# Two transformer blocks on one Trainium2 core: sigmoids and products moved ahead of a split, and a norm's sum of squares moved from VectorE to TensorE

## The chip, the cores and the metric

The kernel runs on one core of a Trainium2 chip. A core has a matrix engine (TensorE, PE in the profile, with its weight loads as PEld), three engines for elementwise work (VectorE or DVE, ScalarE or ACT, GpSimd or POOL), an engine that only issues transfers here (SyncE or SP), and DMA queues. The engines run their own instruction streams in order and wait for each other on semaphores. Matmul results go to PSUM, which has eight banks of 128 x 512 floats here; everything else lies in SBUF or in the device's main memory. The metric is the device time of one execution, in microseconds (us).

## The reference

Two blocks of a model follow each other on a sequence of 1024 tokens of 1024 features. The first joins a gated recurrence and a windowed attention and ends with a gated feed-forward layer; the change doesn't touch it. The second block reads (a `rms_norm` divides by the root of the mean square over the features and multiplies by a gain):

```
h = rms_norm(x, mix_pre_g);  z = h @ w_in
gate_pool = sigmoid(z[..., OFF_GP:OFF_GF]);  gate_fox = sigmoid(z[..., OFF_GF:])
y_pool = pool_mixer(u_pool, pool_w, pool_scale) @ w_pool_br
y_fox  = fox_attention(q, k, v, log_f) @ w_fox_br
merged = gate_pool * y_pool + gate_fox * y_fox
x = x + rms_norm(merged @ w_mix_out, mix_post_g)
h = rms_norm(x, xa_pre_g)
x = x + rms_norm(mem_attention(h, rms_norm(mem, mem_g), w_xq, w_xkv, w_xo), xa_post_g)
h = rms_norm(x, ffn_pre_g)
x = x + rms_norm(conv_ffn(h, w_up, conv_w, conv_b, w_down), ffn_post_g)
```

Two places matter here: the two gated branches (`merged`), and the pair of norms `xa_post_g` and `ffn_pre_g` around the sum after the memory attention. Everything is in single precision.

## The kernel before

All activations are kept with features on the 128 partitions and tokens along the free axis: `XT` holds 8 slices of 128 features by 1024 tokens. A single-precision product is made from three matmuls. Weights and inputs are each split into a high part (rounded by a copy to the type fp32r) and a low part (the value less its high part), and high x high, high x low and low x high are added up in PSUM. For the weights GpSimd makes both parts, from what SyncE has loaded into `raw`, into three slots `wh`, `wl`; for the activations ScalarE makes the high part (`UH`) and VectorE the low one (`UL`). GpSimd starts on a slot when a semaphore says that TensorE is done with what lay there.

The work is a list of stages (Second, Branches, Chain, FFN and so on), each with a method for every engine. What an engine does is written out by hand in these methods, and it does it in that order. A stage that `follows` needs no barrier: its instructions stand right behind those of the stage before, and semaphores alone hold them.

*Branches* makes `merged` in 16 tiles: tile n is for the half i = n // 8 of the output features, the branch pos = n // 4 % 2 (0 pool, 1 attention) and the group f = n % 4 of 128 features. A tile is 4 k-slices of 3 x 2 matmuls (two halves of 512 tokens), into the PSUM pair f (`Branches.tile`, matmuls on L2313). ScalarE loads the 16 gates from main memory (`load`, into four buffers that take turns) and makes their sigmoids; VectorE multiplies a tile by its gate (L2368 for pos 0; L2370 and an addition, L2372, for pos 1) and signals `free`, for which the next tile in the same PSUM pair waits (tile n waits for `free(n - 3)`, the product of tile n - 4). Tiles 0 to 3 use the pooling's features, `UH[:, 0:4]`, which are split long before. Tiles 4 to 7 use the attention's output, `UH[:, 4:8]`, whose parts are made here: `high` on ScalarE (L2342) from the two transfers into `aHf` and `aLf`, `low` on VectorE (L2358). In front of the loads stand the gates' first four; the transfers of the attention's output are issued behind them.

*Chain* does the mixing product, two norms, the memory attention and its output product. Its last part is the `joined` norm, a `HalfNorm` with two phases on each half h of the tokens (512 each). Phase 0 normalizes the output product (`post`) and adds it to `XT`, slice by slice, in `renew`: a scaling (L687) and an addition (L692). Phase 1 normalizes the sum (`split`): its high and low parts (L740, L755) are what the second feed-forward layer multiplies. Each phase needs the sum of squares over all 1024 features: ScalarE squares slice k into one of two buffers (`square`, L598). Then there are two ways. Either VectorE adds up the eight buffers (`accumulate`, L658 for the first two, L661 for the others) and TensorE adds over the partitions with one matmul by a matrix of ones (`add_up`, L665). Or TensorE does both, with eight matmuls by ones that add up in PSUM (`total`, L592), for the pairs (h, phase) listed in `on_tensor`, which before holds (1, 1) only. Behind the sum ScalarE makes a logarithm (L669) and an exponential (L673), each with a table load, and VectorE goes on with the scale.

TensorE's order at the end of Chain is written out in `Chain.tensor`: the out tiles of the second half (`out_tile(KT + t)`, t = 0 to 7, four k-slices of three matmuls each, on L297), with the sum of the first half's second phase between t = 4 and t = 5. The head of the second feed-forward layer (`FFN.head`, L297 too) stands behind them and waits for each slice's low part.

Of the kernel before, what the change touches and what calls it, by code (L numbers as in the profile page):

```python
# [30 lines left out]
KT = D // P  # L31
# [94 lines left out]
def program(nc, a, out):  # L126
# [20 lines left out]
    with ExitStack() as ctx:  # L147
# [28 lines left out]
        ones = sb("ones", [P, P])  # L176
# [357 lines left out]
        class HalfNorm:  # L534
# [13 lines left out]
            def __init__(self, phases, banks, y=None, residual=None, store=False, on_tensor=()):  # L548
                self.on_tensor, self.totals = on_tensor, counter("pooling_full", (KT - 1) * len(on_tensor))
                self.phases, self.banks, self.y, self.residual, self.store = phases, banks, y, residual, store  # L550
# [30 lines left out]
            def beside(self, pe, h, slot, k):  # L581

                if (h, slot, k) == (0, 0, 5 if self.on_tensor else 2):
                    self.add_up(pe, 1, 0)
                if self.on_tensor and (h, slot) == (0, 1) and k < 4:
                    self.total(pe, 2 * k)
                    self.total(pe, 2 * k + 1)

            def total(self, pe, k):

                pe.wait_ge(*self.sq[1](KT + k + 1))
                mm = pe.matmul(PS[:, self.banks[1][1], :], ones[:], self.buf(k % 2, 1), start=k == 0, stop=k == KT - 1)  # L592
                mm.then_inc(self.sums[1].sem if k == KT - 1 else self.totals.sem, 1)

            def square(self, act, h, p, k, src):
                if k >= 2:
                    act.wait_ge(*(self.totals(k - 1) if (h, p) in self.on_tensor else self.acc[h](p * (KT - 1) + max(1, k - 2))))
                act.activation(self.buf(k % 2, h), src, ACT.Square).then_inc(self.sq[h].sem, 1)  # L598
# [1675 lines left out]
        class Branches(Stage):  # L2274
# [17 lines left out]
            def tile(self, pe, n):  # L2292
                i, pos, f = n // 8, n // 4 % 2, n % 4
                slot = segments["branches"][1][pos][0]
                if f == 0:
                    pe.wait_ge(w_ready[slot], use("branches", pos, i) + 2)
                if n == 0:
                    pe.wait_ge(*self.second.mx(32))
                    pe.wait_ge(*self.second.lo(4))
                elif n == 4:  # L2300
                    pe.wait_ge(*self.second.lo(8))
                if n == 2:
                    pe.wait_ge(*self.second.pt_act(self.second.even[32]))
                if n == 3:
                    pe.wait_ge(*self.second.pt_dve(self.second.odd[32]))
                    pe.wait_ge(*self.second.o_done(32))
                if n >= 4:
                    pe.wait_ge(*self.free(n - 3))
                H, L = weights(slot, 4)
                for k in range(4):  # L2310
                    for j, (w, u) in enumerate(((H, UH), (H, UL), (L, UH))):
                        for h in range(2):
                            mm = pe.matmul(PS[:, 2 * f + h, :], w[:, k, f * P:(f + 1) * P], u[:, 4 * pos + k, half(h)],  # L2313
                                           start=(k == 0 and j == 0), stop=(k == 3 and j == 2))
                mm.then_inc(self.full.sem, 1)
# [15 lines left out]
            def scalar(self, act):  # L2331
# [7 lines left out]
                def high(k):  # L2339
                    if k % 2 == 0:  # L2340
                        act.wait_ge(*second.turned_loaded[1 + k // 2](16))
                    act.activation(UH[:, 4 + k, :], (aHf, aLf)[k // 2][:, k % 2, :], ACT.Copy).then_inc(second.hi.sem, 1)  # L2342

                for k in range(4):
                    high(k)
                for n in range(16):
                    sigmoid(n)
                    if n >= 1 and n + 3 < 16:
                        self.load(act, n + 3)
# [3 lines left out]
            def vector(self, dve):  # L2353
# [5 lines left out]

                for k in range(4):  # L2360
                    low(k)
                for n in range(16):
                    i, pos, f = n // 8, n // 4 % 2, n % 4
                    x, g = XTf[:, (4 * i + f) * T:(4 * i + f + 1) * T], sc(f * T, T)
# [11 lines left out]
        class Chain(Stage):  # L2376
# [180 lines left out]
            def tensor(self, pe):  # L2557
# [3 lines left out]
                for s in range(19):  # L2561
# [11 lines left out]
                    if s == 4:  # L2573
                        self.mixed.add_up(pe, 1, 1)
                for t in range(3):
                    self.out_tile(pe, KT + t, (3,))
                for t in range(3, KT):
                    self.out_tile(pe, KT + t)
                    if t == 4:
                        self.joined.add_up(pe, 0, 1)  # L2580

# [111 lines left out]
            def vector(self, dve):  # L2693
# [55 lines left out]
                for s in range(19):  # L2749
# [37 lines left out]
                    for k in {16: (0, 1), 17: (2,), 18: (3, 4, 5)}.get(s, ()):  # L2787
                        joined.renew(dve, 0, (k,))

                joined.accumulate(dve, 1, 0, 1)  # L2790
                joined.renew(dve, 0, (6, 7))
                for t in (2, 3):
# [8 lines left out]
        class TurnOut(Stage):  # L2801
# [35 lines left out]
            def store(self, sp):  # L2837
# [3 lines left out]
                for j in range(4):  # L2841
# [12 lines left out]
        joined = HalfNorm([("post", "xa_post_g_2"), ("split", "ffn_pre_g_2")], ((6, 4), (5, 7)), y=Chain.product, residual=lambda k, h: XT[:, k, half(h)],  # L2854
                          store=True, on_tensor=((1, 1),))
        branches.then = Chain("chain", branches, mixed, joined)
# [137 lines left out]
```

## Time and profile before

| | |
|---|---|
| three timed runs | 2920.51, 2921.78 (median), 2922.21 us |
| the profiled execution, its own time | 2927.9 us |
| its span | 2926.0 us |
| TensorE busy | 2823.0 us, 96% of the span |
| weight loads busy | 2307.3 us, 79% |
| VectorE busy | 1270.6 us, 43% |
| GpSimd busy | 970.0 us, 33% |
| ScalarE busy | 795.1 us, 27% |
| mean granted clock of TensorE | 0.984 |

The span runs from the first to the last instruction that the profiler recorded. Times in a timeline are microseconds from the span's start. A row of a timeline says when an instruction (or several alike, x2) started, how long it took, its engine, its line in the kernel, what it writes and reads, and in brackets how long the engine had been idle and whose work released it. Matmuls are pipelined: one lasts 0.39 us in the rows, but they start 0.23 us apart. A matmul on plain single-precision data, as those by ones, shows as two rows. Branches starts at 1815 us, the last out tiles of Chain lie between 2129 and 2161 us, and the head of the second feed-forward layer behind them.

### The profile page before, as it was taken

What the parts mean: (1) busy time and instruction counts of PE and PEld (TensorE: products, weight loads), DVE (VectorE), ACT (ScalarE), POOL (GpSimd) and SP (SyncE); (2) the same over time, 40 slices, a digit from 0 to 9 for tenths busy, and PEclk for the clock granted to TensorE, in tenths of its full rate; (3) what the DMA queues carried; (4) which work ended last, traced back from release to release, by engine and by line L of the source; (5) the groups of instructions that cost most, each with busy time, mean ns of one, the idle gap of its engine ahead of it and who ended that gap; (6) DMA issues with size and microseconds to landing.
All of it is one profiled execution on the core that took longest, in us unless ns stands there. A gap on an engine that the chain in (4) does not pass through costs nothing.

```text
span 2926.0 us, 35159 instructions
## 1 busy us (share of the span) xinstructions
PE 2823.0 (96%) x13916; PEld 2307.3 (79%) x13916; DVE 1270.6 (43%) x1788; ACT 795.1 (27%) x1234; POOL 970.0 (33%) x1008
## 2 busy tenths in 40 slices
PE   7999988999999999999999998999979999999998
PEld 6889876888888888878797776777658888888886
DVE  4266636543323223255204343458476343433436
ACT  5254426220001101143113333334452111111114
POOL 3622310743333333324332110364125333333330
PEclk9999999999999999999999999999989999999999
DMA  5423331311111111116543232432012111111103
GB/s 206 157 100 101 101 123 40 119 52 63 43 46 54 43 43 57 35 23 134 131 94 91 80 108 85 169 115 87 29 72 72 56 45 43 43 43 43 66 20 115
DMA packets 156934, 230.59 MB, mean 79 GB/s; under 512 B 5285, under 2 KB 116240, under 8 KB 156824
## 3 DMA queue, kind: packets, MB, share of 16 engines
q1 hardware_dynamic: 110448, 136.85, 16.2%
q10 hardware_dynamic: 46375, 92.24, 9.0%
q8 instruction: 73, 1.20, 0.2%
q14 instruction: 38, 0.30, 0.0%
HBM read 181.33 MB, written 47.74 MB: 78 GB/s over the span
## 4 chain that ended last, share of the span: by engine, by line
PE 84%; DVE 9%; ACT 3%; issue 2%; DMA 1%; ACTq 0%; POOL 0%; DVEq 0%; POOLq 0%
PE PS L906 30%; PE PS L297 22%; PE PS L919 10%; PE PS L1263 4%; PE PS L2313 3%; PE PS L1269 2%; PE PS L933 2%; PE PS L1320 2%; PE PS L1958 2%; PE PS L2028 1%; PE PS L2000 1%; PE PS L2016 1%; DVE SC L661 1%; DVE XT L1089 1%; DVE SC L1051 1%
## 5 line engine op out<-in xcount | busy, mean ns | idle before, releaser
L2942 POOL CAST wh<-raw 128x512 fp32r<-128x512 f32 (+1 forms) x488 | 336.6, 704 | 1870.4 <-issue 1185.8
L2946 POOL TENSOR_TENSOR wl<-raw,wh 128x512 fp32r<-128x512 f32 (+1 forms) x488 | 659.5, 1363 | 1.3 <-issue 1.3
L297 PE MATMUL PS<-UH,wh 128*128 128x512 f32 x1040 | 426.4, 410 | 10.6 <-DVE UL L2739 3.0
L297 PE MATMUL PS<-UH,wl 128*128 128x512 f32 x1040 | 407.9, 392 | 0.0
L297 PE MATMUL PS<-UL,wh 128*128 128x512 f32 x1040 | 407.7, 392 | 0.0
L906 PE MATMUL PS<-UL,wh 128*128 128x512 f32 x1280 | 394.1, 389 | 0.0
L906 PE MATMUL PS<-UH,wl 128*128 128x512 f32 x1280 | 394.0, 389 | 0.0
L906 PE MATMUL PS<-UH,wh 128*128 128x512 f32 x1280 | 393.9, 389 | 0.0
L906 PEld LDWEIGHTS PS<-UH,wl 128*128 128x128 f32 x1280 | 240.2, 188 | 50.0
L906 PEld LDWEIGHTS PS<-UL,wh 128*128 128x128 f32 x1280 | 240.2, 188 | 49.9
L906 PEld LDWEIGHTS PS<-UH,wh 128*128 128x128 f32 x1280 | 240.2, 188 | 49.8
L1051 DVE SCALAR_TENSOR_TENSOR SC<-PS,prm,SC 128x1023 f32<-128x1023 f32 x66 | 84.6, 1282 | 442.1 <-ACT SC L983 291.0
L297 PEld LDWEIGHTS PS<-UH,wh 128*128 128x128 f32 x1040 | 196.7, 189 | 72.7 <-issue 19.5
L1089 DVE TENSOR_TENSOR XT<-PS,XT 128x1024 f32<-128x1024 f32 x144 | 174.6, 1223 | 174.6 <-PE PS L919 170.6
L297 PEld LDWEIGHTS PS<-UH,wl 128*128 128x128 f32 x1040 | 196.6, 189 | 42.7
L297 PEld LDWEIGHTS PS<-UL,wh 128*128 128x128 f32 x1040 | 196.8, 189 | 42.2 <-issue 4.2
L919 PE MATMUL PS<-aH,wh 128*128 128x512 f32 x576 | 179.5, 393 | 8.6 <-DVE XT L1089 8.6
L919 PE MATMUL PS<-aL,wh 128*128 128x512 f32 x576 | 177.6, 389 | 0.0
L919 PE MATMUL PS<-aH,wl 128*128 128x512 f32 x576 | 177.4, 389 | 0.0
L999 ACT ACTIVATE aH<-SC 128x1024 fp32r<-128x1024 f32 x40 | 42.4, 1061 | 446.8 <-DVE SC L1077 446.8
L919 PEld LDWEIGHTS PS<-aH,wh 128*128 128x128 f32 x576 | 106.7, 188 | 37.3 <-DVE XT L1089 16.2
L919 PEld LDWEIGHTS PS<-aH,wl 128*128 128x128 f32 x576 | 108.1, 188 | 22.7
(341 smaller groups left out, 3995.2 us busy)
## 6 DMA issues: line engine op xcount, KB each, us to landing
raw<-in_w_up SPq DMA_DIRECT2D x33, 1024.0 KB, 7.2
raw<-in_w_in SPq DMA_DIRECT2D x27, 1024.0 KB, 10.7
raw<-in_w_down SPq DMA_DIRECT2D x22, 1024.0 KB, 4.9
raw<-in_w_gate SPq DMA_DIRECT2D x11, 1024.0 KB, 5.3
raw<-in_w_out SPq DMA_DIRECT2D x8, 1024.0 KB, 6.1
xres<-XT ACTq DMA_DIRECT2D x4, 2048.0 KB, 7.3
zgate<-SC ACTq DMA_DIRECT2D x32, 256.0 KB, 2.0
SC<-zgate ACTq DMA_DIRECT2D x16, 512.0 KB, 4.4
```

What stands on the lines that cost most here:

```text
L297: mm = pe.matmul(PS[:, banks[f], :], w[:, k, f * P:(f + 1) * P], u[:, k, half(h)], start=(k == 0 and j == 0), stop=(k == n_k - 1 and j == 2))
L906: mm = pe.matmul(PS[:, 2 * f + h, :], w[:, k, f * P:(f + 1) * P], u[:, k, half(h)], start=(k == 0 and j == 0), stop=(k == KT - 1 and j == 2))
L919: mm = pe.matmul(PS[:, 4 + 2 * (m % 2) + h, :], w[:, k, m * P:(m + 1) * P], u[:, k, half(h)], start=(k == 0 and j == 0), stop=(k == 1 and ...
L933: mm = pe.matmul(PS[:, bank, :], w[:, k, m * P:(m + 1) * P], u[:, k, half(h)], start=(j == 0 and k == 0 and x == 0), stop=(j == 1 and k == ...
L1051: dve.scalar_tensor_tensor(out=o[:, 1:T], in0=ps[:, 0:T - 1], scalar=w1, in1=o[:, 1:T], op0=ALU.mult, op1=ALU.add).then_inc(s1.sem, 1)
L1089: dve.tensor_tensor(XT[:, m, :], pair(2 + m % 2), XT[:, m, :], ALU.add).then_inc(self.y_free.sem, 1)
L1263: mm = pe.matmul(bank, w[:, k, f * P:(f + 1) * P], x[:, k, half(h)], start=(k == 0 and j == 0), stop=(k == KT - 1 and j == 2))
L1269: mm = pe.matmul(out, x[:, k, t * P:(t + 1) * P], w[:, k, c0:c0 + width], start=(k == 0 and j == 0), stop=(what != "kv" and k == KT - 1 an ...
L1320: mm = pe.matmul(self.level[l % 2][:, n * 64:(n + 1) * 64], c(self.M[l % 2], n), upper, start=True, stop=True)
L2313: mm = pe.matmul(PS[:, 2 * f + h, :], w[:, k, f * P:(f + 1) * P], u[:, 4 * pos + k, half(h)], start=(k == 0 and j == 0), stop=(k == 3 and ...
L2942: pool.tensor_copy(wh[slot][:, cols], raw[slot % 2][:, cols]).then_inc(hi_done[slot], 1)
L2946: low = pool.tensor_tensor(wl[slot][:, cols], raw[slot % 2][:, cols], wh[slot][:, cols].bitcast(F32), ALU.subtract)
```

## The change

In Branches, ScalarE makes the first four sigmoids and issues the loads of gates 4 to 6 before it splits the attention's output, and VectorE makes the first three products before its low parts. TensorE's tile 4 waited for all four low parts ahead of its first matmul; now each k-slice of it waits for its own.

In Chain, (0, 1) joins the list `on_tensor`: the sum of squares of the joined norm's second phase for the first half of the tokens is made by eight matmuls on TensorE, two behind the first k-slices of out tile 2, one behind the last slices of out tiles 0 to 2, two behind tile 3 and three behind tile 4. The seven additions on VectorE and the one matmul behind tile 4 are gone. ScalarE's squares wait, for their buffer, for TensorE's sums in place of VectorE's additions.

```
-                self.on_tensor, self.totals = on_tensor, counter("pooling_full", (KT - 1) * len(on_tensor))
+                self.on_tensor, self.totals = on_tensor, [counter(name, (KT - 1) * (len(on_tensor) > 0)) for name in ("pooling_full", "pooling_hi")]
...
-                    self.total(pe, 2 * k)
-                    self.total(pe, 2 * k + 1)
-
-            def total(self, pe, k):
-
-                pe.wait_ge(*self.sq[1](KT + k + 1))
-                mm = pe.matmul(PS[:, self.banks[1][1], :], ones[:], self.buf(k % 2, 1), start=k == 0, stop=k == KT - 1)
-                mm.then_inc(self.sums[1].sem if k == KT - 1 else self.totals.sem, 1)
+                    self.total(pe, 1, (2 * k, 2 * k + 1))
+
+            def total(self, pe, h, ks):
+
+                for k in ks:
+                    pe.wait_ge(*self.sq[h](KT + k + 1))
+                    mm = pe.matmul(PS[:, self.banks[h][1], :], ones[:], self.buf(k % 2, h), start=k == 0, stop=k == KT - 1)
+                    mm.then_inc(self.sums[h].sem if k == KT - 1 else self.totals[h].sem, 1)

             def square(self, act, h, p, k, src):
                 if k >= 2:
-                    act.wait_ge(*(self.totals(k - 1) if (h, p) in self.on_tensor else self.acc[h](p * (KT - 1) + max(1, k - 2))))
+                    act.wait_ge(*(self.totals[h](k - 1) if (h, p) in self.on_tensor else self.acc[h](p * (KT - 1) + max(1, k - 2))))
...
-                elif n == 4:
-                    pe.wait_ge(*self.second.lo(8))
...
                 for k in range(4):
+                    if n == 4:
+                        pe.wait_ge(*self.second.lo(4 + k + 1))
...
+                for n in range(4):
+                    sigmoid(n)
+                for n in range(3):
+                    self.load(act, n + 4)
                 for k in range(4):
                     high(k)
-                for n in range(16):
+                for n in range(4, 16):
                     sigmoid(n)
-                    if n >= 1 and n + 3 < 16:
+                    if n + 3 < 16:
                         self.load(act, n + 3)
...
-                for k in range(4):
-                    low(k)
                 for n in range(16):
+                    if n == 3:
+                        for k in range(4):
+                            low(k)
...
+                self.joined.total(pe, 0, (0, 1))
                 for t in range(3):
                     self.out_tile(pe, KT + t, (3,))
+                self.joined.total(pe, 0, (2,))
                 for t in range(3, KT):
                     self.out_tile(pe, KT + t)
-                    if t == 4:
-                        self.joined.add_up(pe, 0, 1)
+                    self.joined.total(pe, 0, {3: (3, 4), 4: (5, 6, 7)}.get(t, ()))
...
                     for k in {16: (0, 1), 17: (2,), 18: (3, 4, 5)}.get(s, ()):
-                        joined.renew(dve, 0, (k,))
+                        joined.renew(dve, 0, (k,), sums=False)

                 joined.accumulate(dve, 1, 0, 1)
-                joined.renew(dve, 0, (6, 7))
+                joined.renew(dve, 0, (6, 7), sums=False)
...
-                          store=True, on_tensor=((1, 1),))
+                          store=True, on_tensor=((0, 1), (1, 1)))
```

Two pieces of the instruction order show it (the line numbers of the changed kernel are up to six higher). On ScalarE, at the start of its part of Branches, behind the two loads of the attention's output (SC holds the gates and their sigmoids, aHf and aLf the attention's output, UH the high parts):

```order
+L2337 ACT_TABLE_LOAD
+L2337 ACTIVATE SC<-SC 128x1024 x4
+L2329 DMA SC<-zgate 128x1024 x3
 L2342 ACTIVATE UH<-aHf 128x1024 x2
 L2342 ACTIVATE UH<-aLf 128x1024 x2
-L2337 ACT_TABLE_LOAD
-L2337 ACTIVATE SC<-SC 128x1024 x2
-L2329 DMA SC<-zgate 128x1024
-L2337 ACTIVATE SC<-SC 128x1024
-L2329 DMA SC<-zgate 128x1024
-L2337 ACTIVATE SC<-SC 128x1024
-L2329 DMA SC<-zgate 128x1024
```

Four sigmoids with their table load and three loads of gates have moved ahead of the four high parts, where they stood behind them in turns.

On VectorE, at the end of Chain, while it renews the first half's last slices (SC<-PS,prm,aLf is a scaling, XT<-SC,XT the addition to XT, SC<-SC a sum of squares):

```order
-L661 TENSOR_TENSOR SC<-SC 128x512
-L658 TENSOR_TENSOR SC<-SC 128x512
 L687 SCALAR_TENSOR_TENSOR SC<-PS,prm,aLf 128x512
-L692 TENSOR_TENSOR XT<-SC,XT 128x512
-L661 TENSOR_TENSOR SC<-SC 128x512
-L687 SCALAR_TENSOR_TENSOR SC<-PS,prm,aLf 128x512
-L692 TENSOR_TENSOR XT<-SC,XT 128x512
-L661 TENSOR_TENSOR SC<-SC 128x512
-L692 TENSOR_TENSOR XT<-SC,XT 128x512
-L661 TENSOR_TENSOR SC<-SC 128x512 x5
+L692 TENSOR_TENSOR XT<-SC,XT 128x512 x2
+L661 TENSOR_TENSOR SC<-SC 128x512 x2
```

Between the scalings and additions the sums of the first half are gone; the two that stay at the end belong to the second half's first phase.

## Rows read from the trace of the kernel before

**Rows 1.** The chain of waits of the whole execution, its shares by engine.

```profile
PE 84%; DVE 9%; ACT 3%; issue 2%; DMA 1%; ACTq 0%; POOL 0%; DVEq 0%; POOLq 0%
```

**Rows 2.** TensorE's waits: us in total, times, longest.

```profile
PE PS L665 <- DVE SC L661: 19.5, 6, 10.0
```

**Rows 3.** TensorE's timeline in Branches: start, duration, instruction, idle before.

```profile
1833.74 0.62 PE L2313 MATMUL PS<-UH,wh 128*128 128x512 f32 x2
...
1838.73 0.61 PE L2313 MATMUL PS<-UH,wl 128*128 128x512 f32 x2
1842.22 0.70 PE L2313 MATMUL PS<-UH,wh 128*128 128x512 f32 x2 [2.88 <-DVE XT L2368]
...
1847.55 0.62 PE L2313 MATMUL PS<-UH,wl 128*128 128x512 f32 x2
```

**Rows 4.** Windows: length, busy PE, PEld, DVE, ACT, POOL, granted clock, DMA.

```profile
1843.70:1847.10 3.40, 3.40 (x10) 2.63 (x9) 2.25 (x2) 1.05 (x2) 3.31 (x4) 0.52 0.90 290
2150.00:2154.30 4.30, 4.30 (x9) 2.75 (x10) 1.19 (x2) 2.68 (x4) 0.00 (x0) 0.52 0.31 105
```

**Rows 5.** ScalarE's timeline at the start of Branches (ACTq issues transfers).

```profile
1823.49 1.81 ACTq L2329 DMA_DIRECT2D SC<-zgate  x4
...
1825.88 0.54 ACTq L2177 DMA_DIRECT2D aLf<-o  x1
1833.93 2.01 ACT L2342 ACTIVATE UH<-aHf 128x1024 fp32r<-128x1024 f32 x2 [10.91 <-DMA aHf<-o]
...
1838.47 1.28 ACT L2337 ACT_TABLE_LOAD   x1
1839.77 2.00 ACT L2337 ACTIVATE SC<-SC 128x1024 f32<-128x1024 f32 x2
```

**Rows 6.** Transfers issued at 1824.9 and 1825.9: count, KB, us to landing.

```profile
SC<-zgate ACTq DMA_DIRECT2D x1, 512.0 KB, 6.5
...
aLf<-o ACTq DMA_DIRECT2D x1, 1024.0 KB, 10.5
```

**Rows 7.** VectorE's timeline in Branches: low parts, then the first products.

```profile
1837.54 2.36 DVE L2358 TENSOR_TENSOR UL<-aLf,UH 128x1024 fp32r<-128x1024 f32 x2 [0.16 <-ACT UH L2342]
1840.86 2.36 DVE L2368 TENSOR_TENSOR XT<-PS,SC 128x1024 f32<-128x1024 f32 x2 [0.96 <-ACT SC L2337]
```

**Rows 8.** TensorE's timeline at the last out tiles and the ffn2 head.

```profile
2139.57 0.39 PE L297 MATMUL PS<-UH,wl 128*128 128x512 f32 x1
2149.95 2.08 PE L665 MATMUL PS<-SC,ones 128*128 128x512 f32 x2 [9.99 <-DVE SC L661]
...
2167.17 0.50 PE L297 MATMUL PS<-UH,wh 128*128 128x512 f32 x1
...
2173.65 0.50 PE L297 MATMUL PS<-UH,wh 128*128 128x512 f32 x1 [2.55 <-DVE UL L755]
...
2178.10 1.88 PE L592 MATMUL PS<-SC,ones 128*128 128x512 f32 x4
2179.41 0.79 PE L297 MATMUL PS<-UH,wh 128*128 128x512 f32 x1
```

**Rows 9.** VectorE's timeline: two places of the sums of squares.

```profile
2138.75 1.61 DVE L658 TENSOR_TENSOR SC<-SC 128x512 f32<-128x512 f32 x1 [1.89 <-ACT SC L598]
...
2149.20 2.09 DVE L661 TENSOR_TENSOR SC<-SC 128x512 f32<-128x512 f32 x3 [0.25 <-ACT SC L598]
```

**Rows 10.** ScalarE's timeline: logarithm and exponential behind the first half's sum.

```profile
2152.06 0.69 ACT L669 ACTIVATE SC<-PS,small 128x512 f32<-128x512 f32 x1 [1.59 <-PE PS L665]
2152.77 1.28 ACT L673 ACT_TABLE_LOAD   x1
2154.06 0.60 ACT L673 ACTIVATE PS<-SC 128x512 f32<-128x512 f32 x1
```

**Rows 11.** GpSimd and VectorE in the split, from one timeline.

```profile
2161.43 1.17 POOL L2942 CAST wh<-raw 128x512 fp32r<-128x512 f32 x2 [15.03 <-issue]
...
2165.28 1.28 POOL L2946 TENSOR_TENSOR wl<-raw,wh 128x512 fp32r<-128x512 f32 x1
2165.43 1.69 DVE L755 TENSOR_TENSOR UL<-SC,UH 128x512 fp32r<-128x512 f32 x1
```

## The prediction

> **What bounds the kernel now.** I read the chain of waits first [rows 1]: TensorE carries 84% of the chain that ended last and VectorE 9%, so an edit pays only where TensorE stands still or runs slowly. TensorE's list of waits [rows 2] then names its longest group: 19.5 us before one-matmul sums (L665) that wait for VectorE's additions (L661), 10.0 of them in one place. The diff touches that place. Its few words speak of Branches alone, where TensorE waits too; but it also moves the sums of squares of the joined norm's second phase, first half of the sequence, from VectorE to TensorE.
>
> *Place A, Branches.* TensorE's timeline [rows 3] is to be read for its gaps. Pairs of matmuls follow each other every 0.454 us (11 steps from 1833.74 to 1838.73), 0.227 a matmul. Tile 3 issues its last pair at 1838.73, tile 4 could start at 1839.18 and starts at 1842.22: 3.04 us. The next eight pairs take until 1847.55, 5.33 us where 3.63 would do: 1.70 us lost, and the windows [rows 4] say why: the granted clock was 0.52, the 1.2 GHz level, from 1843.7 to 1847.1. ScalarE's timeline [rows 5] gives the reason of the gap: it stands idle for 10.9 us until the attention's output has landed, splits it, and only then loads its table (1.28 us) and makes its sigmoids (1.0 each). VectorE's first product [rows 7] ends at 1842.1 and frees the PSUM pair that tile 4 needs.
>
> *Place B, the joined norm.* TensorE has issued out tile 4 by 2139.8, stands until 2149.95, makes one sum and goes on [rows 8]; the 4.3 us after it run at 0.52 again [rows 4]. VectorE [rows 9] renews slices and adds up squares meanwhile, and an addition that takes 0.7 us undisturbed (three in 2.09) took 1.61.
>
> **The change, part by part.**
>
> *A.* ScalarE's last issue of a load ends at 1826.4. Gate 3, issued at 1824.9, landed 6.5 us later, at 1831.4, the other gates before it [rows 5, 6]. So: table 1826.5 to 1827.7, sigmoids 0 to 3 done by 1832.5, in time that is idle now. VectorE's products 0 and 1 end by 1831.3; product 2 needs tile 2, done about 1834.0, when tile 3's pairs begin, and ends at 1835.4. ScalarE issues three loads before the split; the third waits for product 2, hence 1835.8. Behind that waiting instruction stand the four high parts, and behind these VectorE's low parts, for which tile 4 waits. High parts (1.0 each): 1836.9, 1837.9, 1838.9, 1839.9; the second half of the attention's output landed 10.5 us after 1825.9, at 1836.4, before its turn. Low parts (1.18 each [rows 7]): 1838.2, 1839.4, 1840.6, 1841.8. Tile 4, six matmuls (1.36 us) for each, wants them at 1839.2, 1840.5, 1841.9, 1843.3: each is there 1.0 to 1.5 us early, and awaiting them singly is what lets tile 4 start before the fourth. Product 3, now behind the low parts, ends near 1843.1; tile 7 wants its PSUM pair three tiles (16 us) after tile 4. The loads issued earlier queue behind the attention's transfers.
> The gap of 3.04 goes, and with it the 1.70 at the low clock: 4.74. GpSimd starts its next weights at tile 3's end, beside the last two low parts, so I take off 0.2: **4.5 us**, bounds 0.7 (all four low parts twice as long, 4.7 us later against a margin of 1.5, so a gap of 3.2, and half of the 1.70 still lost: 4.74 - 3.2 - 0.85) and 4.74.
> A rule bears on that overlap. A VectorE operation with both inputs in SBUF that began at 2165.43, while a GpSimd subtraction (2165.28, 1.28 us) ran, took 1.69 us and ended 0.56 us after it [rows 11]. The Trainium skill, "SBUF — State Buffer", section "SBUF: two separate sides", says that this pair of ports is locked for a whole instruction, so the loser blocks; the trace agrees. By it, each low part can wait out one GpSimd instruction, 1.3 us against a margin of 1.5; without it nothing is lost. The sum is 4.5 or 4.7.
>
> *B.* Removed from VectorE: seven additions like those of [rows 9] (0.7 to 1.6 us each, 5 to 11 in all) and their waits for ScalarE's squares. Added on TensorE: eight sums for one. Four rows of L592 (two sums) take 1.31 us, 2178.10 to 2179.41 [rows 8], so one is 0.655 and eight 5.2. Five of them stand ahead of out tile 4's end: it moves from 2139.8 to 2143.1, inside the present gap. ScalarE's square k now waits for TensorE's sum k-2 instead of VectorE; behind a sum that waits stand the remaining out tiles.
> The end of this stretch is a chain, in steps of the rows' durations. VectorE waits for ScalarE's square of out tile 1 (it came at 2138.75 [rows 9]; 2138.2 with two sums less ahead of it), adds it, 2138.95; then come two scalings and three additions, 3.4 us, plus 1.9 for the port, because GpSimd starts at out tile 3's end (2139.4) and each addition can meet it: 2144.2. ScalarE copies and squares out tile 3 and then makes the last square: 2145.4. Its table load (1.28) ends at 2146.7, by when TensorE has made its last sum (2146.1). From the logarithm at 2152.06 to the exponential's end at 2154.66 [rows 10] it took 2.60: the scale is ready at 2149.3, **5.3 us earlier**.
> TensorE itself would gain more. After the sum (2149.95 + 1.1) 36 matmuls follow, 8.2 us and 2.0 for the low clock (4.3 x 0.48): 2161.2 now, 2154.5 then, 6.7. But the ffn2 head behind them waits for VectorE's split, which starts with that scale: already now slice 4 starts at 2167.17 as its low part ends (2165.43 + 1.69 = 2167.12) [rows 8, 11]. GpSimd's next block starts 6.8 us after the exponential now [rows 10, 11] and 5.5 after it then, so one or two more of VectorE's operations meet it: +1.0 (bounds 0 and 3.25, three operations more with 1.1 each). So slice 4 starts 4.3 earlier, after a new wait of about 2.3. The second norm on ScalarE and the wait of 2.55 before slice 6 (2173.65) hang on that start and move along; 0.1 for a slower sum between: **4.2 us**, bounds 2.0 and 6.7.
> From slice 6 on everything is released by TensorE or by the same chain, GpSimd's weights too.
>
> *Sum.* 4.5 + 4.2 = 8.7 us. The profiled execution would be 2927.9 - 8.7 = 2919.2 (its span 2926.0 - 8.7 = 2917.3); it lies 6.1 above the median of the timed runs, 2921.78, to which the same gain applies: **2913.1 us**, 0.30% less.
>
> **Rivals.**
> 1. *The split gives B back.* Every operation under GpSimd's block pays and the clock falls in the new wait, so that the sum after slice 4 and the slices after it run at the low level (0.3 and 1.3 more): B is 5.3 - 3.25 - 1.6 = 0.5, the total 5.0, 2916.8. For it: slice 4 is bound by that chain already. Against it: three more operations would have to meet a subtraction, and the shift of the block is 1.3 us.
> 2. *A's wait takes another shape.* The third load holds the split 1.9 us longer than now (1833.9 to 1835.8); if the attention's transfer lands later because the new loads share the queue, the fourth low part misses 1843.3 and the clock still drops: A is 0.7, the total 4.9, 2916.9. Against it: what was issued later also landed later [rows 6].
> 3. *Slower: the low clock stays through the ffn2 head.* One wait of 10 us becomes several short ones (before the last sums, slice 4, slice 6). At 0.52 a matmul takes 0.43 instead of 0.227, 0.2 more. If 120 of the head's 192 matmuls ran so, 24 us would go: 2921.8 - 8.7 + 24 = 2937. It decides from (8.7 + 5.8) / 0.2 = 72 slow matmuls. For it: the clock fell after both gaps. Against it: after 10.0 us of standing still the low level held 4.3 us, after 2.9 it held 3.4 [rows 4]. The Trainium skill, "TensorE: Matmul & The Clock Gate", section "HAM oscillation — how this bites in real kernels", warns that waits between bursts of matmuls make the clock drop again each time; the trace shows the drops, none as long as this needs.
> 4. *B does nothing:* squares and sums hand each other the turn, TensorE to ScalarE and back, and the scale comes when it does now. Total 4.5, 2917.3. For it: both engines wait in order; against it: TensorE's 10 us were spent waiting for VectorE, which loses 5 us of work or more.
>
> **How the numbers follow.** Forecast 0.74, rivals 0.11, 0.08, 0.03 and 0.04. About 0.2%, 5.8 us, is what a measurement of this kernel can tell from no change. The forecast's own range is a gain of 6 to 11.4 (both upper bounds). For 8 in 10 I reach into rivals 1, 2 and 4: gains of 3.3 (just inside 2.7, both lower bounds) to 12.3 (1 us more for the clock behind other waits), 2909.5 to 2918.5. Faster: nearly all of 0.74, a third of rivals 1, 2 and 4, 0.81; slower 0.03; within 0.2%, 0.16.
>
> **What would show it.** A: no wait for Branches' products among TensorE's waits, full clock after tile 4's start, the first high part after the sigmoids and about 2 us later than now. B: the wait of 10.0 gone, two or three of under 1.2 us before the sums on L592, the exponential about 9.8 us earlier in the trace (4.5 of A among them), and a new wait of 1 to 3 us on a low part of the split (L755) early in the ffn2 head. It would be wrong with a wait on the low parts in tile 4, with an exponential under 3 us ahead of A's shift, or with GpSimd's weights as a releaser of TensorE.

## The result and the profile after the change

| | changed kernel | kernel before, same chips |
|---|---|---|
| first comparison, 9 runs each | 2912.3 us median (2905.3 to 2915.3) | 2924.75 (2920.5 to 2931.3) |
| ratio, 95% interval | 0.9957 (0.9947 to 0.9968) | |
| second comparison, 11 and 34 runs | 2911.65 us median (2907.9 to 2921.2) | 2922.79 (2918.3 to 2929.3) |
| ratio, 95% interval | 0.9972 (0.9962 to 0.9982) | |
| profiled execution: time, span, clock | 2911.41, 2909.6 us, 0.988 | 2927.9, 2926.0 us, 0.984 |

The change makes the kernel faster, by 12.6 us (9.4 to 15.5) by the first ratio and 8.2 (5.3 to 11.1) by the second. The forecast was a gain of 8.7 and a time of 2913.1. The time is met within 0.8 us in the first comparison and 1.5 in the second, partly by luck: the medians of the kernel before came out 3.0 and 1.0 us above the median of the three runs that the forecast started from (the first nine include these three). By three of the four ways of reckoning it (by medians or by ratio) the gain was sized too small; the traces say where.

The chain of waits of the changed kernel, shares by engine (it answers to [rows 1]):

```profile
PE 83%; DVE 10%; ACT 3%; issue 3%; ACTq 0%; POOL 0%; DMA 0%; DVEq 0%; POOLq 0%
```

TensorE's waits: engine, line, releaser, us in total, times, longest ([rows 2]):

```profile
PE PS L665 <- DVE SC L661: 9.9, 5, 4.0
...
PE PS L297 <- DVE UL L755: 3.5, 2, 2.6
```

The wait of 10.0 is gone from the first group (19.5 in 6 became 9.9 in 5), and the second has one wait more. No line speaks of Branches' matmuls (L2313).

**Place A.** TensorE's timeline at the border of tiles 3 and 4 ([rows 3]): start, duration, instruction, idle before.

```profile
1835.02 0.62 PE L2313 MATMUL PS<-UH,wl 128*128 128x512 f32 x2
1835.47 0.61 PE L2313 MATMUL PS<-UH,wh 128*128 128x512 f32 x2
```

The second row is tile 4's first pair, 0.45 us behind tile 3's last, with no idle time. Two windows answer to [rows 4]: one as far behind tile 1's start as there (20.95 us), and 4.3 us of the last out tiles (length, busy TensorE, granted clock, DMA share, GB/s):

```profile
1839.98:1843.38 3.40, 3.40 (x16) 1.00 0.46 154
2137.80:2142.10 4.30, 4.30 (x21) 1.00 0.55 179
```

Both ran at 0.52 before, now at full clock. ScalarE in Branches ([rows 5]) and VectorE there ([rows 7]):

```profile
1823.39 1.28 ACT L2337 ACT_TABLE_LOAD   x1 [4.10 <-issue]
1824.69 3.02 ACT L2337 ACTIVATE SC<-SC 128x1024 f32<-128x1024 f32 x3
...
1827.92 3.96 ACTq L2329 DMA_DIRECT2D SC<-zgate  x3
1831.93 2.01 ACT L2342 ACTIVATE UH<-aHf 128x1024 fp32r<-128x1024 f32 x2 [2.95 <-DVE XT L2373]
1834.01 2.01 ACT L2342 ACTIVATE UH<-aLf 128x1024 fp32r<-128x1024 f32 x2
```

```profile
1833.02 2.36 DVE L2362 TENSOR_TENSOR UL<-aHf,UH 128x1024 fp32r<-128x1024 f32 x2 [1.50 <-ACT UH L2342]
1835.30 2.77 DVE L2362 TENSOR_TENSOR UL<-aLf,UH 128x1024 fp32r<-128x1024 f32 x2
1837.99 1.21 DVE L2373 TENSOR_TENSOR XT<-PS,SC 128x1024 f32<-128x1024 f32 x1
```

The first four sigmoids fill what was ScalarE's idle time; the third load holds the queue until product 2 is done (3.96 us for three), as forecast, and the split follows.

**Place B.** TensorE from the last out tiles into the ffn2 head ([rows 8]). That head multiplies the eight feature slices of the normalized sum, 0 to 7, one after the other:

```profile
2132.64 2.92 PE L592 MATMUL PS<-SC,ones 128*128 128x512 f32 x6
2135.00 0.79 PE L297 MATMUL PS<-UH,wh 128*128 128x512 f32 x1
...
2150.64 0.50 PE L297 MATMUL PS<-UH,wh 128*128 128x512 f32 x1 [0.88 <-DVE UL L755]
...
2157.12 0.50 PE L297 MATMUL PS<-UH,wh 128*128 128x512 f32 x1 [2.57 <-DVE UL L755]
```

The last three sums (two matmuls each) stand behind out tile 4 without a wait, and out tile 5 follows at once; before, TensorE stood there for 9.99 us. The new wait is the one of 0.88 before slice 4; the one of 2.57 stands before slice 6, as before. ScalarE's logarithm and exponential ([rows 10]), and GpSimd and VectorE in the split ([rows 11]):

```profile
2133.76 0.63 ACT L598 ACTIVATE SC<-XT 128x512 f32<-128x512 f32 x1 [0.21 <-PE PS L592]
2134.41 1.28 ACT L669 ACT_TABLE_LOAD   x1
2135.70 0.69 ACT L669 ACTIVATE SC<-PS,small 128x512 f32<-128x512 f32 x1
...
2137.70 0.60 ACT L673 ACTIVATE PS<-SC 128x512 f32<-128x512 f32 x1
```

```profile
2139.79 0.69 DVE L755 TENSOR_TENSOR UL<-SC,UH 128x512 fp32r<-128x512 f32 x1
...
2143.93 2.14 POOL L2948 CAST wh<-raw 128x512 fp32r<-128x512 f32 x2 [5.91 <-issue]
...
2146.18 1.70 DVE L755 TENSOR_TENSOR UL<-SC,UH 128x512 fp32r<-128x512 f32 x1
...
2149.48 1.11 DVE L755 TENSOR_TENSOR UL<-SC,UH 128x512 fp32r<-128x512 f32 x1
```

The exponential ends at 2138.30, against 2154.66. From the first low part's start to the fifth's end the split takes 10.80 us (2139.79 to 2150.59); before it took 10.97.

**Where the 16.4 us between the two profiled spans lie.** Five stretches, cut at rows that every trace of this study has: the span's start to tile 1's first pair in Branches (a); from there to tile 15's last pair with low weights (b); on to the first sum of the last attention turn that waits 0.2 us on L665 (c); 9.42 us the same in every trace, which end with a wait of 3.0; from the end of that wait to ffn2's slice 6 (d); the rest (e). The clock is the granted one in the first 7 us of d.

| profile | a | b | c | d (clock) | e |
|---|---|---|---|---|---|
| before | 1822.75 | 86.02 | 205.87 | 49.59 (0.56) | 752.35 |
| before, again | 1819.32 | 85.78 | 203.90 | 48.77 (0.77) | 752.21 |
| before, GpSimd later | 1821.50 | 84.51 | 204.09 | 48.86 (0.76) | 752.22 |
| A alone | 1821.68 | 81.27 | 204.04 | 48.86 (0.77) | 751.03 |
| B alone | 1821.61 | 87.57 | 205.91 | 44.54 (0.57) | 752.45 |
| changed | 1819.03 | 81.27 | 204.18 | 43.22 (0.76) | 752.48 |
| changed, again | 1817.68 | 81.27 | 205.74 | 41.80 (1.00) | 751.39 |

Between the two first profiles 16.4 us lie, of these 3.7 in a and 1.7 in c, where nothing was changed. A shows as 4.75 in b, B as 6.4 in d.

### The profile page after: what moved, and what is told of

Its sections match the earlier page's. It is cut to its first block, busy times and chain, and to the rows that moved or that the text cites. A ratio compares the mean times of both kernels' runs of the same rounds, so it can differ in the third digit from the quotient of the medians.

```text
span 2909.6 us, 35174 instructions
## 1 busy us (share of the span) xinstructions
PE 2823.2 (97%) x13930; PEld 2306.5 (79%) x13930; DVE 1265.7 (43%) x1781; ACT 795.3 (27%) x1234; POOL 975.4 (34%) x1008
## 4 chain that ended last, share of the span: by engine, by line
PE 83%; DVE 10%; ACT 3%; issue 3%; ACTq 0%; POOL 0%; DMA 0%; DVEq 0%; POOLq 0%
PE PS L906 29%; PE PS L297 21%; PE PS L919 10%; PE PS L1263 5%; PE PS L2313 3%; PE PS L1269 2%; PE PS L1320 2%; PE PS L933 2%; PE PS L1958 2%; PE PS L2000 1%; PE PS L2028 1%; PE PS L2016 1%; DVE SC L661 1%; DVE SC L1054 1%; DVE SC L1051 1%
```

## The experiments

Changes are against the changed kernel, unless it says otherwise.

### Repeating it, and its two parts alone

A alone takes back everything in the joined norm:

```diff
-                self.joined.total(pe, 0, (0, 1))
 ...
+                    if t == 4:
+                        self.joined.add_up(pe, 0, 1)
```

B alone takes back everything in Branches.

> The changed kernel itself, as the mark for the runs beside it. Theory: A gives 4.8 us (the gap of 3.04 and 1.70 at the low clock) and B some 5.4, together 10 to 11; what was measured above that comes from play of the clock and of the first block, in code that the change doesn't touch. Expected 10 to 11 under the kernel before. Rival: the whole 12.5 us are the change's own, by a third effect; then 12 to 13 again, and the two parts below don't add up to it.

> Branches alone: sigmoids, loads and products ahead of the split, low parts awaited singly; the joined norm's sums stay on VectorE. Theory: 4.5 to 4.8 us under the kernel before, no wait of TensorE before tile 4, full clock there, and the wait of 10 us before the sum in Chain still there. Rival (the gap moves): under 2 us, with a new wait later in Branches. Rival (the parts need each other): more than 6.

> The joined norm alone: its first half's sum of squares on TensorE, Branches as before. Theory: 5 to 6 us under the kernel before (exponential 5.2 earlier, and the split loses nothing beside GpSimd), the gap of 2.9 before tile 4 still there. Rival (my prediction's step, the port costs 1 us more in the split): 4.2. Rival (the parts need each other): a_only and b_only together fall short of the changed kernel by 3 or more.

Measured on the same chips, five rounds: the changed kernel again 2911.65 us; A alone 2917.66, ratio 0.9987 (0.9978 to 0.9996); B alone 2918.40, ratio 0.9984 (0.9975 to 0.9993). By medians that is 11.1, 5.1 and 4.4 us below 2922.79; by ratios 8.2, 3.8 and 4.7. TensorE's row of A alone at the norm's sum, and its wait of B alone in Branches:

```profile
2140.86 2.08 PE L665 MATMUL PS<-SC,ones 128*128 128x512 f32 x2 [10.00 <-DVE SC L661]
```

```profile
PE PS L2313 <- DVE XT L2368: 3.5, 1, 3.5
```

Each alone leaves the other's wait where it was, and the gains add up within the play of these runs (3.8 and 4.7 against 8.2 by ratios, 5.1 and 4.4 against 11.1 by medians). Of the 10 to 11 expected of the changed kernel the medians show 11.1 and the ratio 8.2; for B alone the times can't tell 4.2 from 5 to 6. In the table, A alone has the changed kernel's b and the old d, B alone the reverse, within the spread of the old b. So both parts work, each about half. Rival 4 (B does nothing) falls.

### Branches: the order, the single waits, and the slack

Single waits undone, the order kept:

```diff
-                    if n == 4:
-                        pe.wait_ge(*self.second.lo(4 + k + 1))
+                elif n == 4:
+                    pe.wait_ge(*self.second.lo(8))
```

> The changed kernel, but tile 4 waits for all four low parts ahead of its first matmul, as before. Theory: the fourth low part ends 2.6 us after tile 3's last issue, so a gap of about 2.7 us comes back, and with it some 1.7 at the low clock: 4.4 us slower than the changed kernel, so that the new order on ScalarE and VectorE alone is worth next to nothing. Rival (the order does it, single waits are ornament): within 1 us of the changed kernel. Rival (gap without low clock): 2.7 slower.

Single waits kept, the order undone (ScalarE's and VectorE's loops as before the change):

> The changed kernel with the order of ScalarE and VectorE in Branches as it was before the change (split first, then sigmoids and products); tile 4 still awaits its low parts one by one, and the joined norm keeps its new sums. It completes the four combinations of the new order and the single waits. Theory: without the order the single waits are worth nothing, since tile 4 then waits for the PSUM pair that the first product frees (2.9 to 3.5 us idle as in the profiles with the old Branches), and Branches takes 84.5 to 87.6 us from tile 1's start to tile 15's last pair, where the changed kernel takes 81.27; without the single waits the order alone had 85.71. Rival: the single waits alone shorten the gap to under 2 us, and the two parts add up.

Tile 4's first pair in the one, then in the other:

```profile
1839.14 0.70 PE L2313 MATMUL PS<-UH,wh 128*128 128x512 f32 x2 [2.54 <-issue]
```

```profile
1840.22 1.19 PE L2313 MATMUL PS<-UH,wh 128*128 128x512 f32 x2 [2.66 <-issue]
```

Stretch b is 85.71 us with the order alone and 85.57 with the single waits alone, where the old code has 84.51 to 87.57 and both together 81.27 in every profile. So neither half is worth anything that shows by itself. Counted from tile 1's start, tile 4 starts after 16.44 us in the changed kernel (1835.47 less 1819.03), after 19.47 in the kernel before, 19.25 with the single waits alone and 19.14 with the order alone: the order takes away the wait for the first product, but puts the fourth low part as late as that product was, and only single waits spare tile 4 that part. Undoing them costs 4.44 us in b (4.4 expected). The rival of the run with the single waits alone, that the two add up, falls. Timed, the order alone came to 2918.07 us, 0.9980 (0.9971 to 0.9989), above the whole change by 6.4 us by medians and 2.3 by ratios; the single waits alone have one profile.

Two more runs, one profile each, put one and two idle copies on ScalarE ahead of the split, to find the slack that the forecast gave the low parts:

```diff
+                    for d in range(1 * (k == 0)):
+                        act.activation(sc((4 + d) * T, T), aHf[:, 0, :], ACT.Copy)
```

> The changed kernel with one copy more of 128x1024 on ScalarE ahead of the four high parts (about 1.0 us, its output used by nothing): a test of the slack that I forecast for the low parts. If they are ready 1.0 to 1.5 us ahead of tile 4's need (1.28 us for the first in the trace of the changed kernel), nothing waits: no wait on Branches' pairs, and from tile 1's start to tile 15's last pair 81.27 us, as in the changed kernel, to 0.1. Rival (the slack is eaten by something that the rows don't show): a wait of 0.3 us or more ahead of tile 4.

> As late1 with two such copies (2.0 us). Theory: 0.6 to 1.0 us of wait appears ahead of tile 4, and Branches takes 81.9 to 82.3 us where the clock stays up; if so short a wait is enough to bring the low clock that stood behind the 2.5 to 3.5 us gaps (0 to 2.6 us lost there), up to 84. Rival: the slack is larger than the rows say, 81.27 us stay.

With one, b is 81.34 us and TensorE doesn't wait on L2313. With two, its rows are:

```profile
1834.47 0.70 PE L2313 MATMUL PS<-UH,wh 128*128 128x512 f32 x2 [0.66 <-DVE UL L2364]
...
1839.70 0.74 PE L2313 MATMUL PS<-UH,wh 128*128 128x512 f32 x2 [0.57 <-DVE UL L2364]
```

The first wait is inside the 0.6 to 1.0 expected; the second, for the fourth low part, was not expected (its pair took 3.85 us on VectorE where 2.77 stood above), and b is 83.39, not 82.3. The clock stayed at 1.00. So the slack is over 1.0 us and under 2.0: in the changed kernel the four low parts end 1.2 to 1.7 us before tile 4 takes them, with one copy 0.1 to 0.5, where the forecast had 1.0 to 1.5. What delays the split by 2 us takes back nearly half of A.

### The split under GpSimd's block

The forecast took 1.0 us off B because GpSimd's block of weight splitting (some 10 us without a pause, for ffn2's next weight tile) would meet more of VectorE's split. Here the block waits until five low parts are written, in the changed kernel and in the kernel before:

```diff
+                        if first and (seg, slot) == ("ffn2_head", 1):
+                            pool.wait_ge(*joined.lo[0](5))
```

> The changed kernel with one wait more on GpSimd: the 10 us of its weight split that fall on the split of the joined norm's first half begin only once five of that half's eight low parts are written. Theory 1 (the shared port stretches the split, and it did so before the change as well, so that the +1.0 us in my sum was counted twice): from the first low part's start to the fifth's end 7.5 to 8.5 us, where the changed kernel has 10.8 to 10.9; the 0.9 to 1.0 us wait ahead of ffn2's slice 4 goes; the wait ahead of slice 6 stays at 2.0 to 3.2, as the sum of the second half still stands behind slice 4; the stretch from the end of the 3.01 us wait to slice 6 gets 0.3 to 1.0 us shorter at like clock (41.80 us where the clock is full all along). Rival (the split goes at the pace of ScalarE's high parts): 10.8 us stay, and so does the wait of 0.9 to 1.0. A second rival: the block is late for ffn2's second weight tile, and TensorE waits there for over 0.5 us.

> The kernel before the change with the same wait on GpSimd. If the port stretched the split there too (theory 1), the first five low parts take 7.5 to 8.5 us where the trace of before has 10.97, and ffn2's slice 4 comes 1.5 to 3 us sooner after the exponential (12.5 us in before). If the split under the block is something that only the change brought (my term of +1.0 us), they take 10 to 11 us as before and slice 4 stays 12 to 12.5 us behind the exponential.

> The kernel before the change, unchanged, profiled once more, for the play between profiles of one kernel. If the 4 us that the two first profiles differ by ahead of Branches' tile 1 (1822.75 us against 1819.03), the 1.7 in the attention part between tile 15 and the last turn (205.87 against 204.18) and the low clock of some 6 us behind the 3.01 us wait are play of the execution and not of the change, then at least one of the three comes out different from the first profile of this same kernel by over 0.5 us: the start of tile 1 between 1817 and 1823, the attention part near 204.1 or near 205.8, the last stretch (to slice 6) between 46.8 and 49.6 us. If they belong to the code, all three repeat to 0.3 us.

VectorE's fifth low part, and TensorE's wait before slice 6, in the changed kernel with the later block:

```profile
2150.11 0.68 DVE L755 TENSOR_TENSOR UL<-SC,UH 128x512 fp32r<-128x512 f32 x1
```

```profile
2159.35 0.50 PE L297 MATMUL PS<-UH,wh 128*128 128x512 f32 x1 [3.50 <-DVE UL L755]
```

The five low parts take 8.50 us instead of 10.80: the block's price there is 2.3 us. The wait before slice 4 is gone, as expected. But the wait before slice 6 grew from 2.57 to 3.50, over the 3.2 allowed, since low parts 6 and 7 now stand under the block (2.22 us for two instead of 1.29). Stretch d is 42.99 us, at the clock (0.76) at which the changed kernel had 43.22: 0.2 gained, less than expected. No wait for weights appeared.

In the kernel before, five low parts take 10.97, 9.93 (again) and 9.14 us (later block); neither expectation of that run holds. Against the last, the block cost 1.8 us there in one execution and 0.8 in another. The reason why this didn't matter is in the unchanged kernel's second profile: VectorE's fifth low part and TensorE's first matmul of slice 4.

```profile
2157.79 1.12 DVE L755 TENSOR_TENSOR UL<-SC,UH 128x512 fp32r<-128x512 f32 x1
```

```profile
2160.84 0.39 PE L297 MATMUL PS<-UH,wh 128*128 128x512 f32 x1
```

The low part is done at 2158.91, and TensorE gets to slice 4 1.9 us later. In the first profile the two met to 0.05 us [rows 8, 11], and the forecast took that for a bound.

The same second profile answers for the play: a is 1819.32 us instead of 1822.75, c 203.90 instead of 205.87, with not a line changed. Over all profiles c is either 203.9 to 204.2 or 205.2 to 205.9, with the old code and with the new; the mean granted clock over c is 0.983 at the lower level and 0.975 at the upper (but 0.983 at 205.2, the profile with two idle copies). Stretch a runs from 1819.3 to 1822.8 in the five profiles with the old order in Branches (mean 1821.2), and from 1816.0 to 1821.8 in the nine with the new one (mean 1819.1). The ranges overlap and the chips differ; whether a part of the timed gain, up to 2 us, lies there stays open.

### What is left of the two waits in the ffn2 head

The second half's sum on L665 stands behind slice 4, and slice 6 follows 4.98 us after it in the first traces of both kernels. Putting it ahead of slice 4 uses the 0.9 us in which TensorE waits there:

```diff
-                if (h, slot, k) == (0, 0, 5 if self.on_tensor else 2):
+                if (h, slot, k) == (0, 0, 4 if self.on_tensor else 2):
```

> The changed kernel with the sum of the second half's squares ahead of ffn2's slice 4 instead of slice 5; GpSimd's block stays where it is. Theory: the sum costs nothing in the 0.9 to 1.0 us that TensorE waits there, ScalarE's logarithm follows its table load 1.7 us sooner, and the wait ahead of slice 6 falls from 2.56 to 0.7 to 1.1; from the end of the 3.01 us wait to slice 6 40.0 to 40.4 us at full clock (41.80 in the changed kernel), so 1.4 to 1.8 us faster than it and 11 to 14 us faster than the kernel before. Rival: VectorE's last partial sum is late, the new place waits over 1 us for it, and the stretch gets no shorter than 41.5.

> As block_later, and the sum over the partitions of the second half's squares stands on TensorE ahead of ffn2's slice 4 where it stood ahead of slice 5. Theory: what is left of the wait ahead of slice 6 (2.56) is the second half's scale, whose logarithm waits for that sum on ScalarE; ScalarE is done with its table load 1.68 us before the sum comes. With the sum 1.4 us of slice and 0.9 of wait earlier, the wait ahead of slice 6 falls to 0.3 to 1.2 us, and the stretch from the 3.01 us wait to slice 6 is 39.0 to 40.0 us at full clock (41.80 in the changed kernel); 2 to 2.8 us faster than the changed kernel, so 12 to 14 us faster than the kernel before. Rival: the sum itself waits at its new place for VectorE's last partial sum (over 0.5 us on that line), the gain is under 1 us.

TensorE's waits from slice 4 to slice 6 with the sum moved, and the wait before slice 6 with the sum moved and GpSimd's block later as well, with VectorE's low parts 6 and 7 of that kernel:

```profile
2150.51 0.50 PE L297 MATMUL PS<-UH,wh 128*128 128x512 f32 x1 [0.16 <-DVE UL L755]
...
2152.78 0.50 PE L297 MATMUL PS<-UH,wh 128*128 128x512 f32 x1 [0.61 <-DVE UL L755]
...
2154.76 0.50 PE L297 MATMUL PS<-UH,wh 128*128 128x512 f32 x1 [0.32 <-DVE UL L755]
```

```profile
2157.10 0.50 PE L297 MATMUL PS<-UH,wh 128*128 128x512 f32 x1 [2.25 <-DVE UL L755]
```

```profile
2155.30 3.44 DVE L755 TENSOR_TENSOR UL<-SC,UH 128x512 fp32r<-128x512 f32 x2 [3.33 <-ACT UH L740]
```

With the sum moved, the wait before slice 6 falls from 2.57 to 0.32, and a new one of 0.61 stands before slice 5: 1.1 us in all where 3.5 stood. Stretch d is 42.40 us at a clock of 0.58 in its head, where B alone and the kernel with one idle copy had 44.54 and 44.57 (0.57, 0.58): 2.1 us less, more than the 1.4 to 1.8 expected. Timed it has 2910.78 us against 2921.92 on its chips, 0.9961 (0.9947 to 0.9975). It is faster than the kernel before by 11.1 us by medians (11 to 14 expected); against the changed kernel 2 us are inside the play, and only the trace shows them.

With both edits d is 40.19 at full clock, 1.6 below the changed kernel's 41.80, where 2 to 2.8 were expected, and the wait before slice 6 is 2.25, not 0.3 to 1.2: the block moved away from five low parts fell on the last two, 3.44 us for a pair. Timed: 2915.71 us, 0.9964 (0.9952 to 0.9976), 8.1 us below 2923.84 by medians and 10.5 by ratio, where 12 to 14 were expected. Moving the block moves its price; it isn't worth its wait.

## Why the prediction was right in the main, and where its sum fell short

**A, forecast 4.5, found 4.7.** Put on the axis of before (3.72 us added for stretch a), the third load ends at 1835.6 (forecast 1835.8), the fourth high part at 1839.7 (1839.9), the second and fourth low parts at 1839.1 and 1841.8 (1839.4 and 1841.8), product 3 at 1842.9 (1843.1). So each step that tile 4 hung on held, to 0.3 us. The 0.2 taken off for the port was not needed: GpSimd's cast did stretch the second pair of low parts, 2.77 us for 2.36, but inside the slack. The old code's b is 86.0 on the mean of four profiles, 4.7 above 81.27. What the forecast didn't have is the spread: 3.2 to 6.3 by execution, mostly from the clock behind the gap.

**B, forecast 4.2, found 5.5.** This is the step that failed, by its size. At like clock (0.76 to 0.79 in the head of d) the old norm has 48.77, 48.86 and 48.86 us, the new one 43.22, 43.16 and 43.10 (the order alone and the single waits alone in Branches) and 43.34 (two idle copies): 5.4 to 5.8 less. At the lower clock it is 49.59 against 44.54 and 44.57: 5.0.
The steps up to the exponential held. It ends 16.36 us earlier in the trace, of which 11.13 were there at the out tiles' start: 5.2, forecast 5.3. Against the second profile of before, whose clock is like the changed kernel's, it ends 4.7 earlier, counted from the end of the 3.0 us wait (29.08, then 24.40). The two or three waits of under 1.2 us expected before the sums on L592 are not among TensorE's waits.
The term that failed is the next one: "+1.0" for the split under GpSimd's block, and with it "slice 4 starts 4.3 earlier, after a new wait of about 2.3". Slice 4 started 5.7 earlier at like clock (42.42, then 36.74), and the wait is 0.88 (1.01 in the changed kernel's second profile). Slice 4 stands 12.34 us behind the exponential, where it stood 12.51 in the first profile of before and 13.34 in the second (2147.50 to 2160.84). The price of the block was nearly right (2.3 us now, 0.8 to 1.8 then), but it was added to a base in which, in the profile that was read, the split was already stretched to 10.97 us, and in which the split bounded slice 4 only just. The forecast had the better number beside it: TensorE itself would gain 6.7, and at like clock it does start the ffn2 head 6.7 earlier (36.86, then 30.13). Less the wait that in fact came, 0.9, that is 5.8, against 5.5 found.
A second term was mis-sized without harm: 0.655 us for a sum. It was read up to the start of the matmul behind two sums, 2179.41 [rows 8], but the one behind that starts only at 2180.05, 0.64 us later where 0.23 is usual. So a sum costs 0.86, and eight cost 6.9 and not 5.2; in the changed kernel five of them move out tile 4's end by 4.4 us, not 3.3. The exponential didn't wait for it, as ScalarE's logarithm starts when its table load ends (2135.69 and 2135.70).
The Trainium skill, "SBUF — State Buffer", section "SBUF: two separate sides", has the pair of ports that VectorE and GpSimd share as a lock for whole instructions, whichever came first. The rows agree: the low part at 2146.18 took 1.70 us for 0.69, and GpSimd's first two casts 2.14 for 1.17. That rule prices a single operation; what the kernel pays depends on whether anybody waits for the operation that is late.

**From slice 6 on** nothing was to change: e is 751.0 to 752.5 in all seven profiles of the table, and slice 6 stands 4.98 or 4.99 behind the sum on L665 in both kernels, so the second norm did move along.

**The sum.** 4.7 and 5.5 make 10.2 us. The timed gains are 12.5 and 11.1 by medians, 12.6 and 8.2 by ratios, with intervals 6 us wide. The 16.4 between the two first profiles were 6 us more than the change: 3.7 in a, 1.7 in c and about 1 at the head of d. The unchanged kernel shows differences of that size against itself: 3.4, 2.0 and 0.8.

**The rivals.** 1 (the split gives B back) was refuted by d. 2 (A's wait in another shape) didn't happen, but it is 1 to 2 us away, as the idle copies show. 3 (the low clock stays through the ffn2 head) was refuted: 20 us from 2127.9 ran at 1.00, and the first 48 us of the head, from 2144.0, at a mean of 0.96, as in the first profile of before (0.96 from 2161.5). 4 fell with B alone.

## What to carry to other kernels

When two edits each take away one reason of the same wait, either by itself may give nothing, so try the pair before dropping one. When two engines meet within 0.05 us in one profile, neither is yet the bound: take a second profile of the same kernel, or work out what each would do alone, and add costs only to the one that is later. Before putting a difference of two profiles down to a change, cut both at common rows and take away the stretches whose code is the same.

## What the runs showed of the hardware

The clock's answer to a gap varies between executions of the same code. Tile 4 of the old Branches stood idle for 2.86 to 3.46 us. Windows over what follows tile 4's restart in two kernels with that code, the later GpSimd block in the kernel before, and B alone (length, busy TensorE, granted clock, DMA share, GB/s):

```profile
1841.10:1844.73 3.63, 3.63 (x16) 1.00 0.70 184
```

```profile
1841.66:1846.92 5.26, 5.26 (x13) 0.50 0.71 248
```

After 2.98 us idle the clock was at the full 2.4 GHz for 3.63 us, the time that eight undisturbed pairs take, and next to nothing was lost (the ninth pair started after 3.7); after 3.46 it was at 1.2 GHz (0.50) for all of 5.26 us. Two gaps of 2.88 [rows 3] and 2.86 us lost 1.7 and about 1.5, and gaps of 2.54 (the order alone) and 2.66 (the single waits alone) were also followed by the low level: the eight pairs took 5.3 and 5.1 us. After two waits of 0.66 and 0.57 it stayed at 1.00. So within these lengths the wait alone doesn't tell what the clock will do. The same holds behind the 3.0 us wait at the end of the attention: in its next 7 us the clock was 0.56 or 0.76 to 0.77 with the old norm, and 0.57 to 0.58, 0.76 to 0.79 or 1.00 with the new, worth up to 2.8 us of stretch d (41.80 to 44.57). The Trainium skill, "TensorE: Matmul & The Clock Gate", section "HAM oscillation — how this bites in real kernels", describes a kernel in which the wait before every burst of matmuls let the clock drop. Here such waits did so in most executions and not in all: in five of six with a gap of 2.5 to 3.5 us at tile 4, and in twelve of fourteen behind the 3.0 us wait.
